# Reordering the ends of stages in a 1-core Trainium2 program: norm sums, modulation rows, weight subtractions and the square-root table

### Which function is being tuned?

```python
def rmsnorm(x, g):
    xf = x.astype(jnp.float32)
    y = xf * lax.rsqrt(jnp.mean(xf * xf, axis=-1, keepdims=True) + EPS)
    return (y * g.astype(jnp.float32)).astype(x.dtype)

def first_block(...):
    for l in range(DEPTH):
        xn = rmsnorm(x, norm_mix[l])
        x = x + (even_mixer(xn, ...) if l % 2 == 0 else odd_mixer(xn, ...))
        x = x + memory_cross_attention(rmsnorm(x, norm_mem_q[l]), rmsnorm(mem, norm_mem_kv[l]), ...)
        h = rmsnorm(x, norm_ffn[l])
        x = x + (swiglu(h, ...) if l % 2 == 0 else moe_swiglu(h, ...))
    return rmsnorm(x, norm_final)

def second_block(x, c, ...):
    c_act = jax.nn.silu(c)
    for l in range(DEPTH):
        mod = (c_act @ ada_w[l] + ada_b[l])[:, None, :]
        sh1, sc1, g1, sh2, sc2, g2 = jnp.split(mod, N_MOD, axis=-1)
        h = rms_norm(x, norm1_w[l]) * (1.0 + sc1) + sh1
        x = x + g1 * hybrid_mixer(h, ...)
        h = rms_norm(x, norm2_w[l]) * (1.0 + sc2) + sh2
        x = x + g2 * conv_ffn(h, ...)
    return rms_norm(x, final_norm_w)
```

### What does the change do?

The same operations are made, in another order:

- Start: the squares of the input, their additions and the first quarter's `prep` and `low` stand ahead of the wait for the constants, and that `low` stands ahead of norm 0.
- Memory norm (1): its sums stand behind the scores `f.S` in place of ahead of them, its spread behind the projection `f.v`; its additions go behind the first row maximum, its root behind the exponentials, its reciprocal behind the normalisation. Its squares use another part of Z.
- Residuals ahead of norms 3, 9 and 11: no `low` behind the last block, one in its place between the reciprocal and the multiplication of the norm; the additions of squares come ahead of the `low` of the same block; no modulation row in the `low` of blocks 4 and later, nor in that between reciprocal and multiplication. The gain `gA` is computed ahead of the residuals.
- Norms 4, 8 and 10: a `low` of those that stood behind the norm stands between its reciprocal and its multiplication. The square-root table is loaded at the end of the feed-forward part; the squares of norm 4 stand ahead of the wait for and issue of a small transfer. For norm 8, two `prep` stand ahead of the root.
- In the memory attention, TensorE waits for the evacuations of V in pairs, head by head.

```diff
@@ -393,7 +393,7 @@
...
         G.plan("spread0", 1)
-        for k, n in (("f.q", 4), ("f.f", 1), ("f.k", 4), ("line", 1), ("nrm1", 1), ("f.S", 4), ("spread1", 1), ("f.v", 2), ("f.u", 4),
+        for k, n in (("f.q", 4), ("f.f", 1), ("f.k", 4), ("line", 1), ("f.S", 4), ("nrm1", 1), ("f.v", 2), ("spread1", 1), ("f.u", 4),
                      ("f.vv", 2), ("f.pT", 4), ("f.gm", 4), ("f.pv", 4), ("f.res", 8)):
@@ -485,7 +485,7 @@
...
         def sqb(i, kb):
-            return fm(zs(5, 2) if i == 1 else zs(8, 2), KB)[:, kb, :]
+            return fm(zs(7, 2) if i == 1 else zs(8, 2), KB)[:, kb, :]
@@ -817,7 +817,6 @@
...
                                zs(10)[0:32, 0:SPAN], start=True, stop=True), "line")
-            norm_sums(1)
             q4, k4 = fm(zs(2)), fm(zs(3))
@@ -832,8 +831,9 @@
...
                 G.filled(mm, "f.S", h)
+            norm_sums(1)
+            proj_t("f.v", 0)
             norm_spread(1)
-            proj_t("f.v", 0)
             proj_f("f.u", 0, "f.u")
@@ -883,9 +883,10 @@
...
                     transposes(pvi, h)
-                for i in range(4):
-                    G.wait_drained(pe, f"m{l}.v", i)
-                for h in range(H):
+                for h in range(H):
+                    if h % 2 == 0:
+                        G.wait_drained(pe, f"m{l}.v", h)
+                        G.wait_drained(pe, f"m{l}.v", h + 1)
                     key, pT = f"m{l}.pv", PV[pvi][1]
@@ -1228,9 +1229,10 @@
...
+            squares(0)
+            prep(1)
             act.wait_ge(const_in, 32)
-            norm(0)
-            prep(1)
+            root(0)
             split_x(0)
@@ -1247,10 +1249,10 @@
...
             prep(4)
-            root(1)
             for h in range(H):
...
                 prep()
+            root(1)
             for t in range(2):
@@ -1355,6 +1357,7 @@
...
                 hidden_high(FB - 1)
+                sqrt_table()
                 prep(20 if i < 2 else 18)
@@ -1362,10 +1365,10 @@
...
+            squares(4)
             act.wait_ge(line_out, 16)
-            G.wait_full(act, "ffn0.res", 3)
             act.dma_start(tileR, bass.AP(line_dram, 0, [[1, P], [SPAN, H], [1, S]])).then_inc(tile_in, 16)
-            norm(4)
+            root(4)
             prep(2)
@@ -1460,8 +1463,13 @@
...
             for l in range(2):
-                norm(8 + 2 * l)
-                prep(2)
+                if l == 0:
+                    sqrt_table()
+                squares(8 + 2 * l)
+                if l == 0:
+                    prep(2)
+                root(8 + 2 * l)
+                prep(2 if l else 0)
                 split_x(8 + 2 * l, 48 * l)
@@ -1503,7 +1511,8 @@
...
                 ffn(l + 1, 9 + 2 * l, 48 * l + 24)
-            norm(12)
+            squares(12)
+            root(12)
@@ -1533,13 +1542,13 @@
...
-            def low(n=1):
+            def low(n=1, rows=True):
...
                     dve.tensor_tensor(raw(Q, ring_r), raw(Q), wh(Q).bitcast(F32), ALU.subtract).then_inc(sems["wlo"], 1)
-                    if waiting and unit_no[f"ada{waiting[0][0]}", waiting[0][1]] < unit_no[nm, j]:
+                    if rows and waiting and unit_no[f"ada{waiting[0][0]}", waiting[0][1]] < unit_no[nm, j]:
                         modulation()
@@ -1613,7 +1622,7 @@
...
-            def row_max(i, bias):
+            def row_max(i, bias, after_first=None):
@@ -1625,6 +1634,8 @@
...
                         .then_inc(sems["smax"], 1)
+                    if h == 0 and after_first:
+                        after_first()
@@ -1642,10 +1653,10 @@
...
+            add_squares(0, range(1, 7))
+            low()
             dve.wait_ge(const_in, 32)
-            add_squares(0, range(1, 7))
             norm(0)
-            low()
             x_low("f")
@@ -1669,14 +1680,13 @@
...
             G.drained(dve.tensor_copy(line[:, :], bank[G.bank("line")][0:H, 0:SPAN]), "line")
-            add_squares(1, range(1, 7))
-            norm_column(1)
             dve.wait_ge(early_in, 16)
             causal = swp(EARLY, "causal").rearrange("p (t k) -> p t k", t=2)
-            row_max(0, lambda h: causal)
+            row_max(0, lambda h: causal, after_first=lambda: add_squares(1, range(1, 7)))
             for h in range(H):
...
                 low()
+            norm_column(1)
             W(dve, "vsq", 0)
@@ -1769,15 +1779,17 @@
...
                     residual(f"m{l}.res", blocks=[m])
-                    if m < 4 or l == 0:
-                        low()
                     if m == 4:
...
                         add_squares(3 + 3 * l, [m - 1] if m == 5 else [5, 6])
+                    if m < 4 or (l == 0 and m < 7):
+                        low(rows=m < 4)
             def ffn(i, ni, inst, base=None, gate=None):
-                norm(ni)
+                norm_column(ni)
+                low(rows=False)
+                norm_apply(ni)
                 x_low(inst, base)
@@ -1842,9 +1854,11 @@
...
-            norm(4)
+            norm_column(4)
+            low(rows=False)
+            norm_apply(4)
             x_low("o")
-            low(2)
+            low(1)
             dve.memset(BM[:, :, 0, P:S], NEG)
@@ -2050,8 +2064,10 @@
...
                     add_squares(8, range(1, 7))
-                norm(8 + 2 * l)
-                low(2)
+                norm_column(8 + 2 * l)
+                low(1)
+                norm_apply(8 + 2 * l)
+                low(1)
                 x_low(f"b{l}", o)
@@ -2196,15 +2212,16 @@
...
                 rows_low(f"b{l}.out", zs(10), 4, 4)
+                dlink(dve.tensor_scalar(gA, modc[:, o + 32:o + 40], 1.0, None, ALU.add))
+                dlink(dve.tensor_tensor(gA, gA, col("norm2", 8 * l, 8), ALU.mult))
                 for m in range(8):
                     residual(f"b{l}.res", o + 16, [m])
-                    low()
                     if m == 4:
...
                         add_squares(9 + 2 * l, [m - 1] if m == 5 else [5, 6])
-                dlink(dve.tensor_scalar(gA, modc[:, o + 32:o + 40], 1.0, None, ALU.add))
-                dlink(dve.tensor_tensor(gA, gA, col("norm2", 8 * l, 8), ALU.mult))
+                    if m < 7:
+                        low()
                 ffn(l + 1, 9 + 2 * l, f"ffn{l + 1}", o + 24, o + 40)
```

### What does the profiler show before the change?

How to read it: one execution, slowest core, us unless ns; L and a number is a source line. 1 busy time by engine, 2 the same in 40 slices (tenths; PEclk the granted TensorE clock), 3 DMA queues, 4 the chain that set the end, 5 groups by cost and what they waited for, 6 DMA issues and landing times.

```text
span 2557.2 us, 39433 instructions
## 1 busy us (share of the span) xinstructions
PE 2404.0 (94%) x14884; PEld 2059.4 (81%) x14884; DVE 1953.5 (76%) x2671; ACT 1523.0 (60%) x2078; POOL 4.4 (0%) x8
## 2 busy tenths in 40 slices
PE   6998999899899999999999999996979999979998
PEld 5997999889867676777777777774978998978998
DVE  5765778786579898989898989896776887676664
ACT  4554443455367787878787878685534554534553
POOL 0000000000000000000000000000000000000000
PEclk9999999899989999999999999997989999999999
DMA  8343678545559898989898989894412667412440
GB/s 353 132 165 141 238 273 345 228 184 198 197 201 369 312 368 308 369 310 367 312 367 310 368 311 366 315 364 186 165 66 100 232 231 311 163 68 99 185 162 17
DMA packets 87982, 623.67 MB, mean 244 GB/s; under 512 B 9732, under 2 KB 11304, under 8 KB 12968
## 3 DMA queue, kind: packets, MB, share of 16 engines
q1 hardware_dynamic: 87312, 621.28, 63.7%
q10 hardware_dynamic: 536, 0.53, 0.1%
HBM read 620.72 MB, written 1.05 MB: 243 GB/s over the span
## 4 chain that ended last, share of the span: by engine, by line
PE 89%; DVE 7%; ACT 2%; issue 2%; DMA 0%; ACTq 0%; SPq 0%; DVEq 0%
PE bank L635 14%; PE bank L633 14%; PE bank L634 14%; PE bank L653 11%; PE bank L657 11%; PE bank L654 10%; PE bank L788 2%; PE bank L787 2%; PE bank L785 2%; PE bank L1043 2%; PE bank L980 1%; DVE ring_r L1541 1%; DVE Z L1550 1%; PE bank L991 1%; ACT ring_r L1160 1%
## 5 line engine op out<-in xcount | busy, mean ns | idle before, releaser
L1541 DVE TENSOR_TENSOR ring_r<-ring,ring_r 128x1024 fp32r<-128x1024 f32 x402 | 490.5, 1224 | 269.7 <-ACT ring_r L1160 269.4
L1160 ACT ACTIVATE ring_r<-ring 128x1024 fp32r<-128x1024 f32 x402 | 423.2, 1056 | 343.6 <-PE bank L657 167.5
L653 PE MATMUL bank<-XH,ring_r 128*128 128x256 f32 x2208 | 557.6, 289 | 18.8 <-DVE ring_r L1541 12.8
L654 PE MATMUL bank<-XH,ring_r 128*128 128x256 f32 x2208 | 554.5, 287 | 0.0
L653 PEld LDWEIGHTS bank<-XH,ring_r 128*128 128x128 f32 x2208 | 434.4, 197 | 21.8 <-DVE ring_r L1541 14.0
L1992 DVE TENSOR_TENSOR ring_r<-ring,Z_r 128x1024 fp32r<-128x1024 f32 x336 | 410.9, 1225 | 51.0 <-ACT Z_r L1420 51.0
L1992 DVE TENSOR_TENSOR ring_r<-ring,mhat_r 128x1024 fp32r<-128x1024 f32 x336 | 407.9, 1220 | 38.0 <-ACT mhat_r L1420 36.2
L654 PEld LDWEIGHTS bank<-XH,ring_r 128*128 128x128 f32 x2208 | 434.5, 197 | 0.1
L1420 ACT ACTIVATE mhat_r<-ring 128x1024 fp32r<-128x1024 f32 x336 | 355.9, 1061 | 111.5 <-PE bank L635 109.5
L1420 ACT ACTIVATE Z_r<-ring 128x1024 fp32r<-128x1024 f32 x336 | 356.2, 1061 | 104.5 <-PE bank L635 104.5
L634 PE MATMUL bank<-ring_r,xn_r 128*96 128x512 f32 x896 | 352.6, 394 | 0.0
(11 more groups left out here) (304 smaller groups left out, 3389.2 us busy)
## 6 DMA issues: line engine op xcount, KB each, us to landing
ring<-in_experts SPq DMA_DIRECT2D x336, 1024.0 KB, 6.8
ring<-in_stream SPq DMA_DIRECT2D x246, 1024.0 KB, 7.0
ring<-in_stream SPq DMA_DIRECT2D x6, 512.0 KB, 4.9
xT<-in_xT SPq DMA_DIRECT2D x2, 512.0 KB, 5.3
mhat<-in_memT SPq DMA_DIRECT2D x1, 1024.0 KB, 16.9
swap<-in_early SPq DMA_DIRECT2D x1, 1024.0 KB, 18.8
swap<-in_late SPq DMA_DIRECT2D x1, 1024.0 KB, 10.7
out_T<-xn SPq DMA_DIRECT2D x8, 128.0 KB, 2.0
```

Source lines behind the costliest of these rows:

```text
L653: pe.matmul(dst, hi[:, a], x_hi(kb), start=(n == 0), stop=False)
L654: pe.matmul(dst, lo[:, a], x_hi(kb), start=False, stop=False)
L1160: act.activation(wh(Q), raw(Q), ACT.Copy).then_inc(sems["whi"], 1)
L1541: dve.tensor_tensor(raw(Q, ring_r), raw(Q), wh(Q).bitcast(F32), ALU.subtract).then_inc(sems["wlo"], 1)
```

### What were the times without the change?

| | us |
|---|---|
| median of 3 runs | 2557.62 (2557.2 to 2559.9) |
| the profiled execution's own time | 2558.99 |
| its span | 2557.2 |
| TensorE (PE) busy | 2404.0 (94%) |
| VectorE (DVE) busy | 1953.5 (76%) |
| ScalarE (ACT) busy | 1523.0 (60%) |
| DMA | 621.28 MB on the main queue, 63.7% of 16 engines |

### Did it help?

Change in run time: -1.4%.

The changed kernel takes 2523.51 us (median, 2522.16 to 2524.96) where the kernel before takes 2558.76 us: 35.2 us less, a ratio of 0.9864 (95% interval 0.9851 to 0.9876). The granted TensorE clock, averaged over the profiled execution, rose from 0.961 to 0.971.

A forecast was written before the change was run, and what follows sets the result against it. TensorE was taken to bound the kernel, the gain being its idle time and the low clock that follows. Terms of 9 + 4 + 5 + 6 + 6 = 30 us gave 2528 us, range 2517 to 2541.

The forecast's parts named there:

- Start: Ahead of norm 0: squares and additions ahead of the constants, a 1.23 us subtraction off the chain; about 4 us.
- Memory norm: Between key projection and scores: nearly all the wait goes, first seven score pairs fall from 5.9 to about 3; some 9 us.
- Norms 3, 9 and 11: Subtractions leave these norms' chains, at norm 3 a modulation row too: about 5 us at norm 3, about 3 each at 9, 11.
- Norms 4, 8 and 10: At these norms a table load, or a subtraction behind the multiplication, leaves the chain; about 2 us each.
- The waits for V: TensorE's waits for evacuations of V in the memory attention; the forecast's sum has no term for them.
- The way to a slower time: Additions and modulation rows delay VectorE's subtractions, TensorE waits for each quarter: about 2564 us; slower 0.03.

### Why was the prediction right as a sum, and where its steps failed?

The main cause of the measured outcome is the one forecast: TensorE idled at the ends of stages for work of other engines that it did not need there, and ran at a lower clock behind most of these pauses. It idles 22.9 us less after the change and is busy 11.4 us less for the same 14884 matmuls. By place, the two timelines give 0.4 us to the start, 4.0 to the memory norm, 7.8 to the waits for V in the memory attention, 6.5 to norm 3, 3.9 to norms 9 and 11, and 6.1 to norms 4, 8 and 10, 28.7 us together. Another 5.8 us were gained where no instruction moved. Undoing one part at a time cost 12.7 us (residuals and norms 3, 9 and 11), 8.5 us (norms 4, 8 and 10), 7.6 us (the waits for V) and 4.0 us (the memory norm).

The forecast was 2528 us and 30 us of gain; the time is 2523.5 us. The sum came out near partly by luck, because its errors cancel: 8.6 us too much at the start and the memory norm, nothing for the 7.8 us at V.

- **Start, forecast 4 us, measured 0.4: wrong.** The squares did leave the wait for the constants, and the sums came 3.1 us earlier (9.99 against 13.05 us). But the change also put the first weight copy ahead of the root, and those weights landed only at 13.90 us. And a table load of 1.28 us, which the kernel before made at 0.75 us while it waited for data, fell between the sums and the root: `norm(0)` began with a small square root that loaded the table (`sqrt_table`), and the change leaves it out, so the squares come first and load a set without the square root. The first projection still started 2.1 us earlier, but 1.7 us of that went in a wait for the second subtraction and in matmuls at the slower pace. With the root ahead of the weight copy the first projection started 2.0 us earlier still, and the kernel took 2521.59 us against 2523.51; the trace has the 2.0 us still at norm 2. The prediction named the landing as a limit but kept the 4 us. By the Trainium skill, "ScalarE: Activation LUTs", What ACT_TABLE_LOAD costs, a switch of sets takes about 1283 ns and a drain of about 1380 ns. The 1.28 us agrees; no drain of that size shows here: in the changed kernel the load at 14.97 us followed the copy by 0.01 us, and the root followed the load by 0.02 us.
- **Memory norm, forecast 9 us, measured 4.0: the gain was there and was given back.** The projection of V started 9.6 us earlier, 9.3 without the lead of the start, by the removed wait and by scores at full clock, as forecast (the first seven pairs of scores took 6.1 us, where the forecast read 5.9, and 3.2 after). But the spread now stands behind that projection, and its root behind four heads' exponentials, a weight copy of 1.06 us and a table load of 1.28 us on ScalarE; TensorE waited 3.0 us for it and then ran slower. The prediction followed the norm only to the point where the wait left and not to where its result is next needed. With the root one head earlier the idle time fell to 0.3 us and the kernel took 2519.61 us, 3.9 us less. In that kernel's trace a lead of 4.0 us stands at norm 2; its profiled execution lost it later to the clock, while the three others took 2518.8 to 2520.1 us.
- **Norms 3, 9 and 11, forecast 5 + 6 us, put back 12.7 together, 9.8 to 10.4 by place: right, with norm 3 sized too small and norms 9 and 11 too large.** At norm 3 the 1.23 us of subtraction and 1.14 us of modulation left the stretch between root and reciprocal and another row left the residuals; that place gave 6.5 us in the comparison of the two kernels and 6.0 us when put back. The multiplication did wait for the moved subtraction (TensorE idled 2.2 us between spread and projection, against 1.1 before), which cost less than it gave. Norms 9 and 11 gave 1.8 to 2.0 us each, where the forecast had 3.
- **Norms 4, 8 and 10, forecast 6 us, put back 8.5, 5.9 to 6.1 by place: right in sum, uneven in parts.** The timelines have 3.7 us at norm 4, where a transfer's issue, a table load and a wait for residual blocks left the way of the squares, 1.6 to 1.7 us at norm 8 and 0.5 to 0.8 at norm 10, where the forecast had 2 for each.
- **The waits for V: put at nothing in the sum, measured 7.6 us.** Before, TensorE waited for all four evacuations of V ahead of the first head; the second pair stood on VectorE behind four weight subtractions. The forecast gives no reason for leaving this wait out. It is a small row among the waits of the kernel before (us in total, times, longest):

```profile
PE bank L894 <- DVE Z L1603: 4.3, 2, 2.2
```

  Each pause cost 3.9 us: 2.2 us idle, and the heads' products behind it took 8.5 us in place of 6.8. With the old wait put back alone, both came back.
- **The way to a slower time** was additions and modulation rows pushed into VectorE's later work so that TensorE waits for weights. It did not happen: TensorE's waits for weight subtractions ahead of a projection (L653) fell from 12.8 to 4.4 us, and the new long wait was for ScalarE's root.

What a pause costs beyond its length is read at norm 3. The stretches of idle time and of the slow start behind it, before:

```profile
243.30:255.00 11.70, 3.03 (x12) 2.71 (x12) 7.33 (x15) 2.47 (x6) 0.00 (x0) 0.65 0.60 209
255.00:260.00 5.00, 4.87 (x23) 4.90 (x23) 4.96 (x15) 2.73 (x7) 0.00 (x0) 0.50 0.84 349
```

and after:

```profile
235.10:240.10 5.00, 1.58 (x11) 1.25 (x10) 2.78 (x7) 2.11 (x5) 0.00 (x0) 0.89 0.81 285
240.10:245.00 4.90, 4.83 (x22) 4.86 (x23) 4.86 (x15) 2.67 (x7) 0.00 (x0) 0.50 0.33 137
```

The column behind POOL is the granted clock. The stretch with the pause is shorter by 6.7 us, 5.3 us of it idle time, and still the first 5 us of the projection run at 0.50, 1.2 GHz in place of 2.4. Here the shortened pause kept this part of its cost, and at V the removed one lost it. The Trainium skill ("TensorE: Matmul & The Clock Gate", Part 1) says that the low clock is the default and that activity lifts it; the trace agrees, with 0.50 behind the pause and 1.00 in the unbroken stretches.

What stays open: the 5.8 us gained where no instruction moved, 2.8 us around the experts and twice 1.5 us in the second block. They are steps of the clock like those in the last section; whether the shorter pauses elsewhere brought them about, no run shows. The medians of the two largest parts put back, 12.7 and 8.5 us, hold 2.9 and 2.6 us more than their places show, and steps of the clock between executions are of this size.

### What carries over to other kernels?

When a wait is taken off an engine, follow the moved work to the next place that needs its result and list all that stands ahead of it on its own engine: a weight copy and a table load of 1.06 and 1.28 us ahead of the root made most of a wait of 3.0 us, and with the low clock behind it that wait cost 4 of the 9.3 us. Price a pause of the matmul engine by idle time plus the low clock behind it, and add up small waits too: two waits of 2.2 us were worth 7.6 us. A function's table load belongs in idle time ahead of it; whoever moves the first use of another function to the front should look where that load went.

### What did the hardware show that was not expected?

- The automatic table load can stand behind the wait of its activation: with the root of norm 0 ahead of the first weights, ScalarE was free from 9.3 us, waited for TensorE's sums, and only then, at 11.90 us, loaded the square-root table for 1.28 us.
- The granted clock moves in steps that change the time by about 1.5 us with the same instructions and pauses. Each expert took 129.8 us in the kernel before. In the changed kernel the second took 128.3 us and the third 131.5 us; the stretches (granted clock behind POOL):

```profile
824.00:952.50 128.50, 126.83 (x583) 89.96 (x582) 114.52 (x123) 100.38 (x120) 0.00 (x0) 1.00 0.90 344
952.50:1084.00 131.50, 129.83 (x582) 92.11 (x582) 114.29 (x123) 100.42 (x120) 0.00 (x0) 0.97 0.88 335
```

  The pause ahead of both is 1.6 us. In the profiled execution with the root of the memory norm earlier, all took 129.8 us, and a lead of 4.0 us at norm 2 became 0.7 us behind at the end, by steps like these. What sets them is not shown. A difference of this size between two single executions can't be put down to a change without the timeline.
